# Four convolution projections placed between the k projections of the first head pairs, and the rest spread over the attention slots

### What does this kernel compute?

```python
u = rms_norm(h, g_mix) @ w_in                       # h: (16 meta + 1024, 1024)
c_b, c_c, c_x, p_in, q, k, v = split(u)             # 256 256 256 256 512 512 512 wide
y_conv = c_b * causal_dwconv(c_c * c_x, w_conv)     # depthwise, width 3
y_pool = multiscale_pool(p_in, w_pool, pool_scale)
y_attn = stick_breaking_attention(q, k, v)          # 8 heads of 64
h = h + concat([y_conv, y_pool, y_attn]) @ w_out
h = h + square(relu(rms_norm(h, g_mlp) @ w_up)) @ w_down    # d_ff 4096
return rms_norm(h, g_final)[N_META:]

# stick breaking: weights of one query, over keys j before it
log_keep = log_sigmoid(-z)
between = reverse_cumsum(log_keep) - log_keep
a = exp(log_sigmoid(z) + between)
```

### What was edited?

The order of the chunks and units becomes pool 0, pool 1, k 0, cc 0, cx 0, k 1, cc 1, cx 1 ahead of the slots, and then k 2, k 3, cb 0, cb 1. So four of the six convolution units and both `convolve` calls run before attention; `cc`, `prod`, `r_sq` and `conv` get memory of their own, and `conv` one half for each j, since cb comes much later. The steps of k 2 and k 3 and of the two cb units go to the slots as 8 each in -1 to 6, where before there were 12 each in -1 to 2 (k 2, k 3) and 8 each in 3 to 8 (convolution). The logits of tile 7, the first that needs k 2 and k 3, move from slot 3 to slot 4, directly behind the last k step, and tiles 8 and 9 both stand in slot 5; the other tiles keep their slots. `cap` runs two tiles ahead in place of three. The first four out chunks are multiplied in slots 8, 9, 10, 12 in place of 10 to 13, and the five early splits of the deep ring stand one in each of slots 8 to 12 in place of 11 to 13. The first pool chunk is split before the copies of the row scales, and before attention the low parts of new chunks are made behind the saving of a unit in place of ahead of it. One argument of the program's set-up gives less memory to DMA descriptors, which makes room for the new tiles.

```diff
@@ -51,10 +51,9 @@
 V_CHUNKS = 4
 Q_AT = V_CHUNKS
 POOL_AT = Q_AT + PAIRS
-K_AT = POOL_AT + 2
-CONV_UNITS = [("cc", 0), ("cx", 0), ("cb", 0), ("cc", 1), ("cx", 1), ("cb", 1)]
-CONV_AT = K_AT + PAIRS
-OUT_AT = CONV_AT + len(CONV_UNITS)
+PROJECTIONS = [("pool", 0), ("pool", 1), ("k", 0), ("cc", 0), ("cx", 0), ("k", 1), ("cc", 1), ("cx", 1), ("k", 2), ("k", 3),
+               ("cb", 0), ("cb", 1)]
+OUT_AT = POOL_AT + len(PROJECTIONS)
 DEEP_AT = OUT_AT + 3
 MLP_AT = OUT_AT + KT
 FG = D_FF // BANK
@@ -164,14 +163,8 @@
     win_b = at("win_b", [P, NB, HALO], F32, o + 2048)
     pooled = at("pooled", [P, 2, P], F32, o + 3072)
 
-    o = KR + 3 * CW * 4
-    cc = at("cc", [P, NB, OWN + 2], F32, o)
-    prod = at("prod", [P, NB, OWN + 2], F32, o + 576)
-    r_sq = at("r_sq", [P, NB, OWN + 2], F32, o + 1152)
-    conv = at("conv", [P, NB, OWN], F32, o + 1728)
-
     feat_mixed = at("feat_mixed", [P, 2, 4, P], F32R, FEAT)
-    feat_attn = [at("feat_attn0", [P, 2, 2, P], F32R, o + 2240), at("feat_attn1", [P, 2, 2, P], F32R, FEAT + 2 * 4 * P * 4)]
+    feat_attn = [at("feat_attn0", [P, 2, 2, P], F32R, KR + 3 * CW * 4 + 2240), at("feat_attn1", [P, 2, 2, P], F32R, FEAT + 2 * 4 * P * 4)]
 
     ring_b = [(at(f"rb_hi{i}", [P, CW], F32R, RING + i * 8192), at(f"rb_lo{i}", [P, CW], F32R, RING + i * 8192 + 4096))
               for i in range(RING_B)]
@@ -204,6 +197,10 @@
     r_tok_hi = const("r_tok_hi", [P, NB + 1], F32R)
     r_tok_lo = const("r_tok_lo", [P, NB + 1], F32R)
     stats = const("stats", [P, 16], F32)
+    cc = const("cc", [P, NB, OWN + 2], F32)
+    prod = const("prod", [P, NB, OWN + 2], F32)
+    r_sq = const("r_sq", [P, NB, OWN + 2], F32)
+    conv = const("conv", [P, 2, NB, OWN], F32)
     assert cursor[0] <= nc.sbuf_usable_end, (cursor[0], nc.sbuf_usable_end)
 
 
@@ -229,10 +226,9 @@
 
     K_CUTS = [(0, 352), (352, 352), (704, 336)]
     ROW_CUTS = [(5, N_META, BANK), (6, N_META + BANK, BANK), (7, 0, N_META)]
-    K_UNITS = [("k", p, c) for p in range(PAIRS) for c in range(3)]
-    UNITS = [("pool", 0), ("pool", 1)] + K_UNITS[:2] + [("map", 0)] + K_UNITS[2:] + CONV_UNITS
+    UNITS = [unit + cut for unit in PROJECTIONS for cut in ([(c,) for c in range(3)] if unit[0] == "k" else [()])]
+    UNITS.insert(UNITS.index(("k", 0, 2)), ("map", 0))
     UNIT_ATTN = UNITS.index(("k", 2, 0))
-    UNIT_CONV = UNITS.index(("cc", 0))
     X_PARTS = [(0, 0, HEAD_X), (0, HEAD_X, 256), (0, HEAD_X + 256, LP - HEAD_X - 256)] + [(k, 0, LP) for k in range(1, KT)]
     FIRST = sum(k == 0 for k, _, _ in X_PARTS)
     WARM_STEPS = 10
@@ -287,8 +283,9 @@
 
 
     STEPS = [(u, k) for u in range(UNIT_ATTN, len(UNITS)) for k in range(KT)]
-    SHARES = {-1: 12, 0: 12, 1: 12, 2: 12, 3: 8, 4: 8, 5: 8, 6: 8, 7: 8, 8: 8}
-    OUT_SLOTS = {0: 10, 1: 11, 2: 12, 3: 13}
+    SHARES = {-1: 8, 0: 8, 1: 8, 2: 8, 3: 8, 4: 8, 5: 8, 6: 8}
+    OUT_SLOTS = {0: 8, 1: 9, 2: 10, 3: 12}
+    LOGITS_IN = {s: (s + Z_RING,) for s in range(SLOTS - Z_RING)} | {3: (), 4: (NT,), 5: (NT + 1, NT + 2)}
 
     def steps_in(s):
         begin = sum(n for i, n in SHARES.items() if i < s)
@@ -301,8 +298,7 @@
         return [k for k, i in OUT_SLOTS.items() if i == s]
 
     def chunk_unit(u):
-        kind, i = UNITS[u][:2]
-        return {"pool": POOL_AT, "k": K_AT}[kind] + i if kind in ("pool", "k") else CONV_AT + u - UNIT_CONV
+        return POOL_AT + PROJECTIONS.index(UNITS[u][:2])
 
     def k_rank(u):
         return sum(UNITS[i][0] == "k" for i in range(u))
@@ -313,7 +309,7 @@
     def splits_after(u):
         return [n for n in range(POOL_AT + RING_B, DEEP_AT) if last_unit(n - RING_B) == u]
 
-    EARLY_SPLITS = {11: (0, 1), 12: (2, 3), 13: (4,)}
+    EARLY_SPLITS = {8: (0,), 9: (1,), 10: (2,), 11: (3,), 12: (4,)}
 
     def splits_in(s):
         return ([n for u in units_in(s - 1) for n in splits_after(u)] + [DEEP_AT + i for i in EARLY_SPLITS.get(s, ())])
@@ -766,10 +762,11 @@
             dve.wait_ge(v_meta_made, 1)
             nc.vector.tensor_tensor(v_meta[0:N_META, :], v_meta[0:N_META, :], psum[0:N_META, 2, :], ALU.add).then_inc(v_meta_made, 1)
             split_lo(Q_AT + 3)
+            split_lo(POOL_AT)
             for i, (bank, c0, w) in enumerate(ROW_CUTS):
                 dve.wait_ge(row_ready, 1)
                 nc.vector.tensor_copy(r_row[:, c0:c0 + w], psum[:, bank, 0:w]).then_inc(r_ready, 1)
-            for n in range(POOL_AT, POOL_AT + RING_B):
+            for n in range(POOL_AT + 1, POOL_AT + RING_B):
                 split_lo(n)
             dve.wait_ge(r_ready, len(ROW_CUTS))
 
@@ -813,7 +810,6 @@
 
                 both = psum[:, u % 2, 0:2 * NB * n].rearrange("p (s b t) -> p b t s", s=2, b=NB)
                 if (kind, j) == ("cc", 0):
-                    dve.wait_ge(z_ready, NT)
                     link(nc.vector.tensor_tensor(r_sq[:], own(OWN + 2), own(OWN + 2), ALU.mult))
                 dst = {"cc": cc, "cx": prod, "cb": mixed[:, j, :].rearrange("p (b t) -> p b t", b=NB)}[kind]
                 link(nc.vector.tensor_reduce(dst[:], both, AXIS.X, ALU.add))
@@ -823,14 +819,14 @@
                 elif kind == "cx":
                     link(nc.vector.tensor_tensor(prod[:], prod[:], cc[:], ALU.mult))
                 else:
-                    link(nc.vector.tensor_tensor(dst, dst, conv[:], ALU.mult))
+                    link(nc.vector.tensor_tensor(dst, dst, conv[:, j], ALU.mult))
 
             def convolve(j):
                 w = [vec[:, TAPS + 3 * j + i:TAPS + 3 * j + i + 1] for i in range(3)]
-                link(nc.vector.tensor_scalar(conv[:], prod[:, :, 0:OWN], w[0], None, ALU.mult))
+                link(nc.vector.tensor_scalar(conv[:, j], prod[:, :, 0:OWN], w[0], None, ALU.mult))
                 for i in (1, 2):
-                    link(nc.vector.scalar_tensor_tensor(conv[:], prod[:, :, i:i + OWN], w[i], conv[:], ALU.mult, ALU.add))
-                link(nc.vector.tensor_tensor(conv[:], conv[:], own(OWN), ALU.mult))
+                    link(nc.vector.scalar_tensor_tensor(conv[:, j], prod[:, :, i:i + OWN], w[i], conv[:, j], ALU.mult, ALU.add))
+                link(nc.vector.tensor_tensor(conv[:, j], conv[:, j], own(OWN), ALU.mult))
 
             def save_mixer(u):
                 kind, j = UNITS[u]
@@ -852,14 +848,16 @@
                                         ALU.subtract).then_inc(mixed_split, 1)
 
             for u in range(UNIT_ATTN):
-                for n in splits_after(u):
-                    split_lo(n)
                 if UNITS[u][0] == "k":
                     save_k(u)
                 else:
                     save_mixer(u)
+                for n in splits_after(u):
+                    split_lo(n)
                 if u == 1:
                     queries_lo()
+                if UNITS[u][0] == "cx":
+                    convolve(UNITS[u][1])
             for u in units_in(-1):
                 save_k(u)
 
@@ -907,17 +905,15 @@
                     dve.wait_ge(y_hi_made, 2 * g + j + 1)
                     nc.vector.tensor_tensor(lo, src, hi.bitcast(F32), ALU.subtract).then_inc(y_lo_made, 1)
 
-            for t in range(3):
+            for t in range(2):
                 cap(t)
             softplus(0)
             for s in range(SLOTS):
                 if s + 1 < SLOTS:
                     softplus(s + 1)
-                if s + 3 < SLOTS:
-                    cap(s + 3)
+                if s + 2 < SLOTS:
+                    cap(s + 2)
                 for u in units_in(s - 1):
-                    if UNITS[u][0] == "cx":
-                        convolve(UNITS[u][1])
                     if u == len(UNITS) - 1:
                         split_mixed()
                 if s == NT:
@@ -1205,8 +1201,8 @@
                         mix_out(k, n)
                 for u, k in steps[len(steps) // 2:]:
                     project(u, k)
-                if s + Z_RING < SLOTS:
-                    logits(s + Z_RING)
+                for t in LOGITS_IN.get(s, ()):
+                    logits(t)
             weigh(SLOTS - 1)
             for k in range(4, KT):
                 mix_out(k, 0)
@@ -1311,7 +1307,7 @@
     col = {"cb": 0, "cc": CONV, "cx": 2 * CONV, "pool": 3 * CONV, "q": 3 * CONV + POOL}
     col["k"], col["v"] = col["q"] + ATTN, col["q"] + 2 * ATTN
     chunks = [flat(win[:, 2 * j:2 * j + 2, col[kind]:col[kind] + ATTN]) for kind in "vq" for j in range(V_CHUNKS)]
-    for kind, j in [("pool", 0), ("pool", 1)] + [("k", p) for p in range(PAIRS)] + CONV_UNITS:
+    for kind, j in PROJECTIONS:
         chunks.append(flat(win[:, :, col[kind] + j * P:col[kind] + (j + 1) * P]))
     chunks += [flat(wout[:, k, :]) for k in range(KT)]
     for kind, f, j in MLP:
@@ -1346,7 +1342,7 @@
                         "x_rows": rows, "vecs": v, "w_pool": np.ascontiguousarray(np.asarray(w_pool)[0]),
                         "g_final": np.asarray(g_final), "w_all": w_all})
 
-    nc = program(bacc.Bacc("TRN2", target_bir_lowering=False, num_devices=CORES))
```

(1 more changed line is left out.)

### What does the profiler show before the change?

The page is one execution under the profiler, slowest core; times in us unless marked ns, Lnnn a source line. Parts: engine busy times, 40 slices in busy tenths (PEclk is TensorE's granted clock), DMA queues, the critical chain, the costliest instruction groups (busy, mean ns, idle before and its releaser), DMA issues.

```text
span 292.4 us, 3880 instructions; the slowest of 8 cores (289.6 to 292.4 us)
## 1 busy us (share of the span) xinstructions
PE 273.8 (94%) x1420; PEld 229.3 (78%) x1420; DVE 203.7 (70%) x292; ACT 167.9 (57%) x228; POOL 45.1 (15%) x56
## 2 busy tenths in 40 slices
PE   7999999989999999999998586999999999998982
PEld 3788888669999999999898563678888888876851
DVE  4578307175720364359999998799999888777983
ACT  3566778454122333325566273878967777676762
POOL 6000000100212233132121140004203202020100
PEclk9999999999999959999999799999999999999998
DMA  6999995339220200022329876759999999999901
GB/s 178 304 300 326 334 300 202 100 101 244 88 58 16 72 0 2 0 72 50 95 76 327 259 270 208 255 191 258 303 353 326 337 348 336 326 335 315 342 17 72
DMA packets 17075, 59.19 MB, mean 202 GB/s; under 512 B 2320, under 2 KB 2448, under 8 KB 17056
## 3 DMA queue, kind: packets, MB, share of 16 engines
q1 hardware_dynamic: 17056, 58.94, 61.8%
HBM read 58.41 MB, written 0.52 MB: 202 GB/s over the span
## 4 chain that ended last, share of the span: by engine, by line
PE 42%; DVE 26%; DMA 21%; issue 5%; ACT 4%; SPq 0%; DVEq 0%; ACTq 0%
DMA raw<-w_all 19%; PE psum L1103 15%; PE psum L1004 13%; DVE rc_lo L708 8%; DVE rb_lo L708 5%; PE psum L1127 2%; DMA x_raw<-xt 2%; DVE sp L881 2%; ACT rc_hi L525 2%; PE psum L1026 2%; DVE sp_lo L899 2%; PE psum L1161 1%; PE psum L1052 1%; PE psum L1256 1%; PE psum L1036 1%
## 5 line engine op out<-in xcount | busy, mean ns | idle before, releaser
L708 DVE TENSOR_TENSOR rc_lo<-raw,rc_hi 128x1024 fp32r<-128x1024 f32 x49 | 61.8, 1289 | 8.1 <-ACT rc_hi L525 7.2
L708 DVE TENSOR_TENSOR rb_lo<-raw,rb_hi 128x1024 fp32r<-128x1024 f32 x39 | 47.3, 1228 | 21.8 <-ACT rb_hi L525 20.8
L525 ACT ACTIVATE rc_hi<-raw 128x1024 fp32r<-128x1024 f32 x49 | 50.4, 1056 | 10.9 <-DMA raw<-w_all 10.8
L1103 PE MATMUL psum<-xt_hl,rb_hi 128*128 128x352 f32 (+2 forms) x224 | 53.6, 326 | 1.0 <-DVE rb_lo L708 1.0
L525 ACT ACTIVATE rb_hi<-raw 128x1024 fp32r<-128x1024 f32 x39 | 40.8, 1056 | 16.7 <-PE psum L1103 10.7
L1103 PEld LDWEIGHTS psum<-xt_hl,rb_hi 128*128 128x128 f32 x224 | 39.3, 195 | 1.5 <-DVE rb_lo L708 1.4
L1103 PE MATMUL psum<-xt_hl,rb_lo 128*128 128x352 f32 (+2 forms) x112 | 36.1, 322 | 0.0
L1004 PE MATMUL psum<-wv_hi,xt_hl 128*128 128x512 f32 x112 | 35.2, 394 | 0.1
L513 POOL TENSOR_TENSOR m_buf<-m_buf 128x512 f32<-128x512 f32 x8 | 13.7, 1718 | 84.6 <-ACT m_buf L678 84.6
L1004 PEld LDWEIGHTS psum<-wv_hi,xt_hl 128*128 128x128 f32 x112 | 21.1, 188 | 5.2 <-issue 0.5
L1004 PE MATMUL psum<-wv_lo,xt_hl 128*128 128x512 f32 x56 | 22.0, 393 | 0.0
(11 more groups left out here) (191 smaller groups left out, 549.8 us busy)
## 6 DMA issues: line engine op xcount, KB each, us to landing
raw<-w_all SPq DMA_DIRECT2D x91, 512.0 KB, 9.2
row<-x_rows SPq DMA_DIRECT2D x9, 512.0 KB, 6.3
x_raw<-xt SPq DMA_DIRECT2D x7, 520.0 KB, 12.0
x_tok<-x_rows SPq DMA_DIRECT2D x1, 512.0 KB, 5.1
g_final_b<-g_final SPq DMA_DIRECT2D x1, 512.0 KB, 10.5
out<-o_buf SPq DMA_DIRECT2D x2, 256.0 KB, 2.2
head<-head SPq DMA_DIRECT2D x1, 396.0 KB, 3.7
x_raw<-xt SPq DMA_DIRECT2D x1, 256.0 KB, 5.2
```

Source lines behind the costliest of these rows:

```text
L525: nc.scalar.activation(parts(n)[0], raw[raw_slot(n)][:], ACT.Copy).then_inc(hi_done, 1)
L708: nc.vector.tensor_tensor(lo, raw[raw_slot(n)][:], hi.bitcast(F32), ALU.subtract).then_inc(lo_done, 1)
L1103: ins = nc.tensor.matmul(dst, w, x, start=(k == 0 and i == 0), stop=(k == KT - 1 and i == len(passes) - 1))
```

### How long did it take before?

| | |
|---|---|
| median of 3 runs | 298.72 us |
| lowest, highest | 297.28, 299.21 us |
| the profiled execution's own time | 294.13 us |
| its span on the slowest core | 292.4 us |
| spans of the 8 cores | 289.6 to 292.4 us |
| granted TensorE clock, mean of each core | 0.977 to 0.986 |
| PE busy, of the span | 273.8 us (94%) |
| DVE busy | 203.7 us (70%) |
| ACT busy | 167.9 us (57%) |
| POOL busy | 45.1 us (15%) |

### What was predicted before the run?

The prediction took VectorE to bound the kernel behind the k projections. Attention ending 3 us sooner, near 179, plus 1 us in front, passed nearly whole through the MLP: 4 us less, 294.7 us, between 290 and 300.

### What happened to the run time?

The edit cost 5.1% of the run time.

| | before | after |
|---|---|---|
| median | 298.97 us (4 runs) | 310.6 us (4 runs) |
| lowest, highest | 297.28, 302.5 us | 310.41, 311.82 us |
| spans of the 8 cores of the profiled execution | 289.6 to 292.4 us | 306.0 to 308.8 us |
| granted clock, mean of each core | 0.977 to 0.986 | 0.941 to 0.955 |

The ratio is 1.051, with a 95% interval of 1.0473 to 1.0548. In some executions of a program on eight cores one die runs at a lower clock and takes some per cent longer; the ratios here leave those out while the medians keep them (the two medians of the table divide to 1.039, not 1.051), and where only one or two others remain, single times stand in place of an interval.

What follows compares the result with a forecast made beforehand.

Steps and rivals of the forecast that it cites:

- VectorE's rate as the bound of the attention slots: Behind the k projections VectorE, busy 19.15 and 19.22 of 20 us from 130 to 170, bounds the kernel.
- 36 us of VectorE work: From tile 7's logits at 143: VectorE's some 52 us less the work moved away, so attention ends near 179, 3 us sooner.
- the prediction's sum: Whole kernel: attention 3 us sooner and 1 us won in front make 4 us less, 294.7 us.
- the strongest way to be slower: Last seven slots paced by waits at 4.6 us, plus tile 7's stall: 302 us; chance of over 1% slower 0.14.
- The convolution steps and the k steps: TensorE: 8.3 us of convolution ahead of attention, k steps spread to slot 4; last k step near 140 instead of 129.5.
- 1 us in front: Before attention: the 1.14 us pool chunk split no longer stands between row scales and TensorE, saving 1 us.
- pass through to the end: In the MLP behind attention, fed at 244 GB/s, an earlier start should reach the end nearly whole.
- The stall at the logits of tile 7: Directly behind the last k step, logits wait for VectorE, ScalarE and GpSimd to finish that unit: 2.5 us, so 143.
- The gain forecast for moving the convolutions: Whole kernel: moving VectorE work out of the full stretch, with the pool split moved, gives 4 us less.

### Why was the prediction wrong?

The cause of the outcome is the place of `cap`. The change makes `cap` run two key tiles ahead of the slot in place of three, behind softplus in VectorE's order. Put into the kernel before by itself, this took it from 298.06 to 314.17 us (ratio 1.0593); put into the kernel with only the early convolution order, it took that from 1.4% shorter than the kernel before (293.7 us) to 4.3 and 5.0% longer (308.4 and 309.6 us). Turned round in the changed kernel (`cap` ahead of softplus, nothing else), it gave back 8.5 us, 310.6 to 302.1 (by the ratios to the kernel before, 1.051 to 1.017, about 10). In the trace it is the wait of Exp for `cap`: 14.3 us before, 45.5 us after, 47.1 us in the kernel before with two tiles, 24.4 us with the order turned, 7.6 us in the fastest kernel.

- The prediction took VectorE's rate as the bound of the attention slots: between 130 and 170 it was busy 19.15 and 19.22 of each 20 us, so less work for it had to mean less time. This fits the schedule before, and was wrong as a rule for the new one. The Trainium skill ("Perfetto Trace Analysis", Identifying the Most-Contended Engine) tells to find the engine with the highest occupancy; the trace of the kernel before agrees for these 40 us (TensorE, to be judged by its weight loads, had 18.88 and 13.55), and in the trace of the changed one no engine is near full between 130 and 190. The busy share says what bounds a schedule only as long as the order of waits stays. The change moved the wait: with `cap` behind softplus, ScalarE and VectorE take turns (`cap`, Exp, Ln, weights, high part, low part, softplus, next `cap`: 7.0 us in the round from 180.34 to 187.35), and VectorE was busy 36.9 us of the 60 between 130 and 190. The step that failed is this one: the prediction read 36 us of VectorE work as 36 us of time, from the logits of tile 7 at 143 to the end of attention at 179. That stretch took 56.4 us (142.25 to 198.6), with VectorE busy 31.8 of them. Its work was even less than counted; the 24.6 us in which it waited were counted as nothing.
- The line that does it was in the diff (`cap(s + 3)` to `cap(s + 2)`), and the prediction's sum left it out. It named slots paced by a chain of waits as the strongest way to be slower, at 4.6 us a slot, 302 us in all. The kind was right, the pace wasn't: it took the pace of the kernel before, where the `cap` of the next tile was done before the softplus of the one at hand, so that the ring ran over two slots. The ring's rounds with a chunk to split took 6.0 to 7.0 us (161.45 to 187.35, four rounds). Followed through the new order with the durations of the kernel before, the ring could have been added up beforehand: `cap` of a tile of 448 columns 0.62, Exp and Ln 0.58 each, weights 0.42, high part 1.05, low part 1.23, softplus with its splits 2.11 up to the next `cap`, 6.6 us in all. The changed kernel took 6.4 for that round (173.96 to 180.34).
- The convolution steps and the k steps were costed about rightly: they were to put the last k step 10.9 us later, less 1 us in front. It ended at 138.4, forecast near 140 from the 129.5 of a core that was late by 3 us; from the seven other cores (126.6 in the middle) to those of after (138.1) it is 11.5 us. The 1 us in front, for the pool split moved ahead of the row scales, was about right too: the first projection starts at 63.3 to 64.0 us before and 62.2 to 63.5 after. And what attention gains or loses does pass through to the end, as forecast: from its end to the end of the span both kernels take 108 to 110 us.
- The stall at the logits of tile 7, the first that need the last k unit, was forecast at 2.5 us and measured at 3.8, and behind it came a cost that the sum lacked: the logits of the tile ran at half clock (0.50) and took 4.0 us in place of 2.2. Dealing out the k steps one slot earlier, so that there is no stall, gained nothing that shows while `cap` stood behind softplus (310.38 us, one time), and 2.6 us with `cap` ahead of it (302.1 to 299.45 us).
- The gain forecast for moving the convolutions, 4 us, came out for that part alone. With the order of chunks and units changed (and with it the placing of the low parts before attention and the memory of the new tiles, which no run separates) the kernel takes 293.69 us, 1.4% less than before (0.9829 to 0.99). That the number is the forecast's is partly luck, since the forecast was for another schedule. Attention ended 2 to 3 us sooner in its profile (178.2 to 181.0 against 180.5 to 183.8 on the cores), as forecast; but VectorE was no longer full between 150 and 170 on six of eight cores (15.1 to 17.0 of 20 us), so its rate was not all that bounded these slots.

Why `cap` had to move is seen in the order of the program: with the k steps spread to slot 4 and the logits of tile 7 behind them, a `cap` three tiles ahead would stand in slot 4 on VectorE ahead of the saving of the last k unit, for which its own logits wait. So the spreading called for the shorter distance, and the shorter distance cost more than the spreading could bring. A kernel with the spread steps and `cap` three ahead for every tile but that one wasn't tried.

What stays open is the rest between the changed kernel with both repairs (`cap` ahead of softplus, k steps one slot earlier; ratio 1.0063) and the kernel with the early convolutions and `cap` three ahead (0.9864). The first still has Exp waiting 20.7 us for `cap` against 7.6, but it also has its out products and splits in other slots, and no run separates these.

### What carries over to other kernels?

A busy share near full proves a bound only for the order of instructions that it was measured in. When a change shortens the distance by which one engine works ahead of another, write down the ring that this closes (each step with its duration, up to the same step of the next tile) and compare its sum with the work per tile of the busiest engine; take the larger of the two as the estimate of the new pace (here the ring's 6.6 us, against 6.4 measured). And when several things move together, look first for the one that was moved only to make room for the others: here it was the distance of `cap`, three made two, and by itself it cost the kernel before 16 us.

### What did the runs show of the hardware?

The granted clock follows the waits of other engines. With only the distance of `cap` changed in the kernel before, the clock in the three stretches of 20 us from 130 to 190 went from 1.00, 0.91 and 1.00 to 0.83, 0.77 and 0.81, though TensorE's work was the same.

A low granted clock in a stretch need not cost much. In the fastest kernel, that with the early convolution order alone (293.69 us), the cores differed within one execution: two had a clock of 0.66 and 0.67 between 150 and 170, two had 0.91. From their first projection to the last low part of attention the former took 117.4 us each, the latter 116.0 and 116.1. So a clock lower by a quarter over 20 us goes with 1.3 us more.

A core can also be late by itself. In the profiled execution of the kernel before, one of eight cores had a clock of 0.83 between 90 and 110, the others 1.00, and it ended the k projections some 3 us after them and attention 1 to 3 us after them. Differences between two kernels that are read from one core each should be checked on the others.
